# Two reorderings in a two-block kernel: gates ahead in the mixer tail, last keys and scores in the differential mixer

## The edit

In the mixer tail the order of gates and the banks change: gates 0, 2 and 3 are computed before merge 24 waits for the sum so far, then gate 1, each in a bank of its own, and the conversion of the third weight unit is put before the delta rule's output. In the differential mixer VectorE rotates the last keys before it waits for the exponential of lambda and prepares the gains, ScalarE takes that exponential before the first value copy, the low part of unit 11 comes after the first mask, and TensorE issues the scores of the unit after next behind the transposes instead of ahead of the value projection.

```diff
--- before.py
+++ after.py
@@ -136,15 +136,24 @@
         STEPS.append(("merge_rest", 20 + c))
 STEPS += [("merge_rest", 22), ("b_end",)]
 _put(("b_uw",), [("tail_hi", 0), ("tail_hi", 1), ("tail_hi", 2)])
-_put(("b_o", 3), [("tail_lo", 0), ("tail_lo", 1)])
-STEPS += [("y_parts",), _MERGE[23], ("tail_lo", 2), _MERGE[24], ("tail_hi", 3), ("tail_lo", 3), _MERGE[25], ("tail_hi", 4),
-          ("out_parts", 0), ("tail_lo", 4), _MERGE[26], ("out_parts", 1), _MERGE[27], ("tail_hi", 5), ("out_parts", 2), ("tail_lo", 5), _MERGE[28],
+_put(("b_o", 3), [("tail_lo", 0), ("tail_lo", 1), ("tail_lo", 2)])
+STEPS += [("y_parts",), _MERGE[23], ("tail_hi", 3), ("tail_lo", 3), _MERGE[24], ("tail_hi", 4), _MERGE[25], ("tail_lo", 4),
+          ("out_parts", 0), _MERGE[26], ("out_parts", 1), ("tail_hi", 5), _MERGE[27], ("out_parts", 2), ("tail_lo", 5), _MERGE[28],
           ("tail_hi", 6), ("out_parts", 3), ("tail_lo", 6), _MERGE[29], ("tail_hi", 7), ("out_parts", 4), ("tail_lo", 7),
           _MERGE[30], ("out_parts", 5), _MERGE[31], ("out_parts", 6), ("out_parts", 7), ("tail_hi", 8), ("tail_hi", 9), ("tail_lo", 8), ("tail_lo", 9), ("angles",), ("sines",)]
 
 
 TAIL = 24
 TAIL_PLACE = 1, 3, 2, 0, 1, 2, 3, 0, 2, 1
+TAIL_GATE_UNIT = 0, 2, 3, 5
+TAIL_BRANCH_UNIT = 1, 4
+TAIL_BANKS = 0, 1, 4, 5, 2, 3, 0, 1
+
+
+def merge_bank(k):
+
+    return TAIL_BANKS[k - TAIL] if k >= TAIL else k % 2
+
 
 
 def ada_source(A, k):
@@ -1158,47 +1167,51 @@
                 j = marks["tail"].index(n)
                 return [w.rearrange("p (m n) -> p m n", n=wide) for w in (tail_hi[TAIL_PLACE[j]], w_lo[:, n % R, :])]
 
-            def split_gate(bank, d, g):
-
-                g = tail_weights(g, 256)
+            def split_gate(d):
+
+                g = tail_weights(marks["tail"][TAIL_GATE_UNIT[d // 2]], 256)
                 for c in range(DT):
-                    mm3(P[:, bank, 0:S], [part[:, c, (d % 2) * 128:(d % 2) * 128 + 128] for part in g], (xm_hi[:, c, :], xm_lo[:, c, :]),
+                    mm3(P[:, TAIL_BANKS[d], 0:S], [part[:, c, (d % 2) * 128:(d % 2) * 128 + 128] for part in g], (xm_hi[:, c, :], xm_lo[:, c, :]),
                         start=c == 0, stop=c == DT - 1)
 
-            def split_merge(bank, d, g, w):
-
-                if d != 1:
-                    split_gate(bank, d, g)
+            def tail_merge(d):
+
+                if d >= 6:
+                    pe.wait_ge(sem("merged"), TAIL + d - 5)
                 if d == 0:
+                    pe.wait_ge(sem("merged"), TAIL - 1)
+                    for ahead in (0, 2, 3):
+                        split_gate(ahead)
                     pe.wait_ge(sem("merged"), TAIL)
-                    split_gate(1 - bank, 1, g)
-                w = tail_weights(w, 512)
-                if d == 0:
+                    split_gate(1)
                     t.see("xm")
+                elif d >= 4:
+                    split_gate(d)
+                w = tail_weights(marks["tail"][TAIL_BRANCH_UNIT[d // 4]], 512)
                 for c in range(4):
-                    x = mm3(P[:, bank, S:2 * S], [part[:, c, (d % 4) * 128:(d % 4) * 128 + 128] for part in w],
+                    x = mm3(P[:, TAIL_BANKS[d], S:2 * S], [part[:, c, (d % 4) * 128:(d % 4) * 128 + 128] for part in w],
                             [y_parts[:, h, c, :] for h in range(2)], start=c == 0, stop=c == 3)
                 t.tell(x, "branch_psum")
 
             def begin_merge(k):
 
                 n, d = BRANCH_ORDER[k // DT], k % DT
-                if d == 0 and k < TAIL:
+                if d == 0:
                     pe.wait_ge(sem("y%d" % n), 4 if n == 2 else 1)
                 if k < 2:
                     pe.wait_ge(sem("proj_out"), t.sent["proj"] - 1 + k)
                 if d % 2 == 0:
-                    held["g"] = tail_unit() if k >= TAIL else take().rearrange("p (m n) -> p m n", n=256)
+                    held["g"] = take().rearrange("p (m n) -> p m n", n=256)
                 if d % 4 == 0:
-                    held["w"] = tail_unit() if k >= TAIL else take().rearrange("p (m n) -> p m n", n=512)
-                if k >= 2 and k != TAIL + 1:
+                    held["w"] = take().rearrange("p (m n) -> p m n", n=512)
+                if k >= 2:
                     pe.wait_ge(sem("merged"), k - 1)
 
             def p_merge(k):
+                if k >= TAIL:
+                    tail_merge(k - TAIL)
+                    return
                 begin_merge(k)
-                if k >= TAIL:
-                    split_merge(k % 2, k % DT, held["g"], held["w"])
-                    return
                 merge_part(k, 0, DT + 4)
 
             def merge_part(k, first, last):
@@ -1256,6 +1269,8 @@
                     if step in pe_steps:
                         pe_steps[step](*which)
                 t.see("b_read")
+                unit[0] += 6
+
                 def out_rows(k, i):
 
                     if k == 1:
@@ -1720,8 +1735,6 @@
                 pe.wait_ge(sem("turned"), t.sent["turn"])
                 for n, (i, hg) in enumerate(units):
                     if n + 2 < len(units):
-                        scores(n + 2)
-                    if n + 2 < len(units):
                         values(n + 2)
                     if n == 7:
                         pe.wait_ge(sem("s_read"), 8)
@@ -1735,6 +1748,8 @@
                             x = pe.transpose(P[:, 2, (2 * k + j) * 128:(2 * k + j) * 128 + 128],
                                              pr_d[:, k, j * 128:j * 128 + 128], ident[:, :])
                     t.tell(x, "pt")
+                    if n + 2 < len(units):
+                        scores(n + 2)
                     pe.wait_ge(sem("pt_out"), t.sent["pt"])
                     pe.wait_ge(sem("proj_out"), values_from + n + 1)
                     for k in range(2):
@@ -1982,7 +1997,7 @@
                 if k >= 2:
                     act.wait_ge(sem("merged"), k - 1)
                 a.see("branch_psum")
-                f(sg[:, k % 2, :], P[:, k % 2, 0:S], ACT.Tanh, "sg", scale=0.5)
+                f(sg[:, k % 2, :], P[:, merge_bank(k), 0:S], ACT.Tanh, "sg", scale=0.5)
 
             def a_tail_hi(j):
 
@@ -2280,9 +2295,9 @@
                     turned([dst[:, 0:4, r], dst[:, 4:8, r]])
 
                 a_project(n, {12: lambda: head_columns(0, qT_d), 13: lambda: head_columns(1, qT_d), 14: lambda: high(unit[0], (11,))})
-                values_out(0)
                 a.see("lam_in")
                 f(st[:, 56:58], st[:, 56:58], ACT.Exp, "lam_exp")
+                values_out(0)
                 for i in range(2):
                     head_columns(i, kT_d)
                 def head_roots(hg, fn):
@@ -2682,7 +2697,7 @@
                 v.see("sg")
                 if d % 2:
                     v.mark("unit_used", d % 4 // 2 + 1)
-                p = P[:, k % 2, S:2 * S]
+                p = P[:, merge_bank(k), S:2 * S]
                 if k < DT:
                     stt(merged[:, d, :], sg[:, k % 2, :], 1.0, p, ALU.add, ALU.mult, "merged")
                 else:
@@ -3178,6 +3193,10 @@
                 lam = lamb[:, :].rearrange("p (a b c) -> p a b c", a=2, b=2)
                 tt(h[:, 0, 0:128].rearrange("p (a c) -> p a c", a=2), lam[:, :, 0, :], lam[:, :, 1, :], ALU.mult)
                 v.done(dve.tensor_reduce(st[:, 56:58], h[:, 0, 0:128].rearrange("p (a c) -> p a c", a=2), AX.X, ALU.add), "lam_in")
+                for i in range(2):
+                    dve.wait_ge(sem("proj_out"), proj_before[0] + 15 + i)
+                    apply_rope(i, D + 512, 8)
+                    v.mark("roped")
                 v.see("lam_exp")
                 tt(st[:, 58:59], st[:, 56:57], st[:, 57:58], ALU.subtract)
                 ts(st[:, 58:59], st[:, 58:59], LAM_INIT, None, ALU.add)
@@ -3186,14 +3205,10 @@
                 split_shift(sub + 1)
                 v.done(dve.memset(hid[:, 0, 0:128], 0.0))
                 copy(hid[:, 0, 128:256], causal_neg[:, :])
-                for i in range(2):
-                    dve.wait_ge(sem("proj_out"), proj_before[0] + 15 + i)
-                    apply_rope(i, D + 512, 8)
-                    v.mark("roped")
-                low(unit[0], (11,))
                 ts(st[:, 59:60], cols[:, V_SUB:V_SUB + 1], 1.0 - LAM_INIT)
                 mask = hid[:, 0, 128:256], hid[:, 0, :]
                 masked_rows(0, 0, mask[0], bigs_d)
+                low(unit[0], (11,))
                 for n in range(8):
                     i, hg = n // 4, n % 4
                     kw = 128 * (i + 1)
```

## The program it belongs to

```python
merged = sum(sigmoid(x @ w_in[:, gate_n]) * (y_n @ w_branch[n]) for n in branches)
out = merged @ w_out
```

```python
q = apply_rope(proj[..., :B_QK].reshape(B, S, 2, B_HEADS, B_HEAD_DIM), cos, sin)
k = apply_rope(proj[..., B_QK:2 * B_QK].reshape(B, S, 2, B_HEADS, B_HEAD_DIM), cos, sin)
v = proj[..., 2 * B_QK:].reshape(B, S, B_HEADS, B_V_DIM)
lam_val = (jnp.exp(jnp.sum(lam32[0] * lam32[1])) - jnp.exp(jnp.sum(lam32[2] * lam32[3])) + lam_init)
s = jnp.einsum('btchd,bschd->bchts', q_b, k32) * scale      # causal
p = jax.nn.softmax(s, axis=-1)
a = p[:, 0] - lam_val * p[:, 1]
o = rmsnorm(jnp.einsum('bhts,bshe->bthe', a, v32), subln_g) * (1.0 - lam_init)
```

## The kernel as it stood

| | us |
|---|---|
| time, median of 3 runs (2012.7 to 2013.3) | 2012.97 |
| the profiled execution's own time | 2022.09 |
| its span in the trace | 2020.4 |
| TensorE busy (matmul) | 1907.1 (94%) |
| VectorE busy | 1402.4 (69%) |
| ScalarE busy | 977.2 (48%) |

### Profiler output for the unedited kernel

How to read it: one execution, slowest core, us unless ns; L and a number is a source line. 1 busy time by engine, 2 the same in 40 slices (tenths; PEclk the granted TensorE clock), 3 DMA queues, 4 the chain that set the end, 5 groups by cost and what they waited for, 6 DMA issues and landing times.

```text
span 2020.4 us, 30004 instructions
## 1 busy us (share of the span) xinstructions
PE 1907.1 (94%) x11911; PEld 1638.2 (81%) x11911; DVE 1402.4 (69%) x1912; ACT 977.2 (48%) x1392; POOL 80.7 (4%) x173
## 2 busy tenths in 40 slices
PE   8999999989899999997999987999999999789998
PEld 7988787869488888876999873799989999648997
DVE  3873453636789889797787784587869876646755
ACT  4664401224477777774433545433454445464333
POOL 7000000000000000000000000000000000000000
PEclk9999999989899999997999988999999999899999
DMA  8543432116989999994888630499669957226653
GB/s 247 162 147 126 146 105 84 42 44 249 377 313 355 333 324 355 350 348 161 298 305 292 207 128 21 167 333 326 216 228 325 324 197 242 77 88 210 229 187 105
DMA packets 218567, 442.97 MB, mean 219 GB/s; under 512 B 12940, under 2 KB 163750, under 8 KB 201040
## 3 DMA queue, kind: packets, MB, share of 16 engines
q1 hardware_dynamic: 211888, 424.70, 60.9%
q0 software_dynamic: 6560, 16.63, 2.5%
HBM read 440.16 MB, written 1.14 MB: 218 GB/s over the span
## 4 chain that ended last, share of the span: by engine, by line
PE 66%; DVE 7%; ACT 5%; DMA 2%; issue 1%; SPq 0%; DVEq 0%; ACTq 0%
PE P L810 65%; ACT merged L1772 1%; DVE w_lo L2396 1%; DVE h L2349 1%; ACT w_hi L1806 1%; DVE xs L2349 1%; DMA ring<-in_w_up 1%; DMA ring<-in_ffn_w_up 1%; ACT sparse_slot L1772 1%; ACT proj L1772 1%; ACT st L1772 1%; DVE w_lo L2838 0%; PE P L1431 0%; DVE merged L2342 0%; DMA ring<-in_w_gate 0%
## 5 line engine op out<-in xcount | busy, mean ns | idle before, releaser
L810 PE MATMUL P<-x_parts,w_hi 128*128 128x256 f32 x2496 | 448.4, 282 | 2.7 <-DVE w_lo L2396 2.7
L2396 DVE TENSOR_TENSOR w_lo<-ring,w_hi 128x1024 fp32r<-128x1024 f32 x302 | 352.5, 1220 | 79.4 <-ACT w_hi L1806 78.8
L810 PEld LDWEIGHTS P<-x_parts,w_hi 128*128 128x128 f32 x2496 | 386.2, 188 | 14.2 <-issue 5.2
L810 PE MATMUL P<-w_hi,x_parts 128*128 128x256 f32 (+2 forms) x1504 | 372.6, 334 | 8.6 <-DVE w_lo L2838 4.4
L810 PE MATMUL P<-x_parts,w_lo 128*128 128x256 f32 x1248 | 350.4, 281 | 0.0
L1806 ACT ACTIVATE w_hi<-ring 128x1024 fp32r<-128x1024 f32 x302 | 299.3, 1051 | 99.6 <-DMA ring<-in_ffn_w_down 65.7
L2838 DVE TENSOR_TENSOR w_lo<-ring,w_hi 128x1024 fp32r<-128x1024 f32 x240 | 280.7, 1221 | 32.1 <-ACT w_hi L2045 29.5
L810 PEld LDWEIGHTS P<-w_hi,x_parts 128*128 128x128 f32 x1504 | 256.9, 190 | 43.9 <-issue 12.3
L2045 ACT ACTIVATE w_hi<-ring 128x1024 fp32r<-128x1024 f32 x240 | 240.7, 1052 | 90.1 <-DMA ring<-in_w_up 32.9
L810 PEld LDWEIGHTS P<-x_parts,w_lo 128*128 128x128 f32 x1248 | 235.1, 188 | 0.0
L810 PE MATMUL P<-w_lo,x_parts 128*128 128x256 f32 (+2 forms) x752 | 232.4, 331 | 0.0
(11 more groups left out here) (507 smaller groups left out, 2740.4 us busy)
## 6 DMA issues: line engine op xcount, KB each, us to landing
mod_w<-in_ada_w SPq DMA_DIRECT2D x52, 1024.0 KB, 10.9
ring<-in_ffn_w_up SPq DMA_DIRECT2D x44, 1024.0 KB, 9.9
ring<-in_ffn_w_down SPq DMA_DIRECT2D x44, 1024.0 KB, 5.2
ring<-in_w_in SPq DMA_DIRECT2D x40, 1024.0 KB, 5.8
ring<-in_w_gate SPq DMA_DIRECT2D x40, 1024.0 KB, 5.3
ring<-in_w_up SPq DMA_DIRECT2D x40, 1024.0 KB, 5.3
ring<-in_w_down SPq DMA_DIRECT2D x40, 1024.0 KB, 5.4
ring<-in_ffn_w_gate SPq DMA_DIRECT2D x40, 1024.0 KB, 5.6
```

The costliest lines, as they stand in the source:

```text
L810: return pe.matmul(o, l, r, start=start, stop=stop, **kw)
L2396: dve.tensor_tensor(w_lo[:, slot, c:c + half], ring[:, slot, c:c + half], w_hi[:, slot, c:c + half].bitcast(F32), ALU.subtract).then_inc(s ...
```

## Measured

The edit saved 0.65% of the run time.

| | before | changed |
|---|---|---|
| time, median (4 runs each) | 2013.13 us | 2000.53 us |
| range | 2012.7 to 2018.5 | 1998.97 to 2005.0 |
| the profiled execution's own time | 2022.09 us | 2005.0 us |
| its span | 2020.4 us | 2003.3 us |
| matmul busy | 1907.1 us | 1897.9 us |

The ratio is 0.9935, 95% interval 0.9912 to 0.9958: 12.6 us less by the medians.

A forecast was written before the change was run, and what follows sets the result against it. TensorE was taken to set the end in both changed places, with idle time made by order. 5.5 us (tail) + 9 us (before the loop) - 1 us (loop) = 13.5 us, from 2013.0 to 1999.5 us, range 1995.0 to 2006.5 us.

The forecast's parts named there:

- The tail, 5.5 us: Mixer tail: three gates ahead of the merge wait remove 3.0 us of wait and 2.5 us of slow matmuls.
- the second term: Mixer tail: the gate after the wait runs at full clock instead of half, saving 2.5 us.
- Before the loop, 9 us: Differential mixer: rotating the last keys first saves TensorE 7.7 us of wait and 1.5 us of clock, about 9 us.
- The clock term: Differential mixer, before the head loop: 1.5 us saved because the key transposes no longer run slowly.
- The loop, minus 1 us: Head loop: moving scores behind the transposes is a net loss of 1 us.
- six filled waits: Head loop: scores fill TensorE's 0.81 us wait for transposed weights six times, gaining some 5 us.
- a serial loop of TensorE and VectorE: Head loop, units of 256 keys: VectorE waits longer for scores, 6.8 us a unit against 5.8 to 6.5 us.
- The weight stream would move with the tail.: Behind the mixer: the weight stream should move with the mixer tail; no size of its own.
- The way to be slower: Head loop: TensorE idles enough per unit to halve its clock over some 45 us, giving 2020 us; chance 0.02 slower.

## Looking back

### Why the prediction was right in the sum, and where a term was off

The forecast was 1999.5 us from 5.5 us in the mixer tail, 9 us before the head loop and 1 us lost in it. Measured were 2000.53 us against 2013.13 us, a ratio of 0.9935 (0.9912 to 0.9958), and 2003.38 us in a second measurement (0.9953, 0.9936 to 0.9971). The forecast gain of 13.5 us stands against 12.6 us in the first and 9.5 us (5.8 to 12.9 us) in the second, so that the first came so near is partly luck.

The main cause of the gain is that two holes of TensorE were closed by order alone. In the differential mixer the last keys no longer wait behind a 6.16 us stall of VectorE for one tiny exponential and behind the gains (another 4.0 us): the key transposes came 7.8 us earlier, and the second mask 9.9 us. Little of the stall was the exponential itself. ScalarE had first waited 3.16 us for the product of a value copy ahead of it, then loaded a table in 1.28 us, and the exponential took 0.20 us. In the mixer tail three gates run in the time in which the delta rule's output is finished: its last merge came 5.4 us earlier. With only these two parts, the scores in their old place, the kernel took 1999.45 us, 13.9 us below the kernel before by the ratio. What each of the moves in the differential mixer brings (the keys ahead, the exponential ahead of the value copy, the low part behind the first mask) is not shown, since they were only tried together.

**The tail, 5.5 us.** The kernels with the new tail have their last merge 34.4 to 35.1 us behind the delta rule's output, where the old tail needs 39.99 and 40.06 us when the clock falls. The forecast was 3.0 us of wait and 2.5 us of slow matmuls. The sum was right for that case, but the second term was taken as certain. An execution with the old tail and the same 3.00 us wait kept a granted clock of 1.00, and its last merge came at 38.28 us. So by the last merge the new order is worth 3.7 us without any fall of the clock (38.28 - 34.55), and the fall another 1.7 us (39.99 - 38.28). Where the fall happens, its cost is the 2.5 us forecast: from the start of the tail's first gate until the first branch product was done TensorE took 14.76 us with it and 12.21 us without. The execution without the fall lost 0.56 us of its lead again to a later wait for VectorE's merge. So the sum holds for executions in which the clock falls; how often it falls there in the timed runs is not known.

**Before the loop, 9 us.** The forecast was 7.7 us of wait and 1.5 us of clock. It was 9.9 us at the second mask (21.65 against 11.78 us behind the sum that feeds the exponential). The wait was sized right: the key transposes came 7.8 us earlier. The clock term was too small: from these transposes to the scores of the second unit TensorE took 8.72 us before and 6.45 us after, 2.3 us less, with transposes of 1.03 us instead of 1.97 us and a granted clock of 1.00 over the first 14 us (before 0.78). The low part of one weight unit, now behind the first mask, added nothing: the second mask started right behind it, 1.08 us after the start of its scores, where it had been 0.85 us before. The sum, the second unit's scores and its mask before, then the last two after:

```profile
1720.33 0.29 DVE L3180 TENSOR_REDUCE st<-h 128x2 f32<-128x128 f32 x1
...
1741.13 0.72 PE L810 MATMUL P<-w_hi_slot,rowbc 64*128 64x128 f32 x8
...
1741.98 0.69 DVE L2349 SCALAR_TENSOR_TENSOR proj<-P,hid 128x512 f32<-128x512 f32 x1 [3.78 <-PE P L810]
```

```profile
1721.83 0.72 PE L819 MATMUL P<-w_hi_slot,rowbc 64*128 64x128 f32 x8
...
1722.91 0.68 DVE L2364 SCALAR_TENSOR_TENSOR proj<-P,hid 128x512 f32<-128x512 f32 x1
```

**The loop, minus 1 us.** The forecast set a gain from six filled waits against a serial loop of TensorE and VectorE, and took the loop as a small loss. The mechanism was right: a wide unit's transposes stood 6.9 us apart (6.8 us forecast), because its scores hang on the transposes of the unit two before it and VectorE waits 1.7 to 1.9 us for them. Up to the weights of the seventh unit this cost 4.0 us (49.39 us with the moved scores, 45.40 us with the early keys alone). Then 3.2 us came back, since the last unit's weights followed 2.66 us behind the seventh's and not 5.88 us: ScalarE began that unit's exponentials 2.8 us behind its mask, not 6.0 us. At the weights of the eighth unit 0.8 us was lost, at the first normalization 1.2 to 1.8 us. This term was undersized, and the timed loss of the moved scores alone is larger still, 4.8 us (2.6 to 7.3 us). In its trace 1.4 us of that are there at the first normalization, and 3.1 us come behind it, where the output projection ran slower; the same 3.0 us came in an execution whose differential mixer was the old one, so they are not shown to be an effect of the order. How much of the timed loss is order stays open. At the last normalization the changed kernel (76.13 and 77.12 us) and the one with the scores put back (77.38 us) hardly differ, and in the whole the medians of 2003.38 and 1999.45 us have ratios whose intervals overlap.

**The weight stream would move with the tail.** It did, and neither gained nor lost: the stretch between the two mixers took 1211.8 to 1217.6 us in eight executions, in kernels with the old tail (1213.4 to 1216.6 us) as in those with the new; the changed kernel itself took 1211.8 us once and 1217.6 us once. These 5.8 us are no effect of the change, and 4.8 us of them are why the first two spans differ by 17.1 us and not by less. The start varies too: the delta rule's output came at 441.4 to 449.0 us in the eight traces. One place where the difference arises is the end of the experts: what took the 60 us from 905 us before took the 58 us from 899 us after (256 and 254 matmuls recorded). Windows inside it, before and after, where TensorE was busy 9.84 us in each, but for 40 matmuls at a clock of 0.50 and for 66 at 0.72:

```profile
935.00:950.00 15.00, 9.84 (x40) 8.60 (x40) 11.53 (x18) 3.88 (x9) 1.05 (x2) 0.50 0.01 2
```

```profile
929.00:944.00 15.00, 9.84 (x66) 9.35 (x66) 11.73 (x18) 4.44 (x9) 1.05 (x2) 0.72 0.02 8
```

**The way to be slower** that the forecast named was a clock halved in every unit of the loop. It did not come: the granted clock was 1.00 from the second mask to the weights of the seventh unit. It came behind the 4.08 us wait at the end, where the windows after read:

```profile
1760.00:1765.00 5.00, 1.42 (x7) 1.19 (x8) 4.17 (x14) 3.00 (x9) 0.00 (x0) 0.84 0.27 92
1765.00:1770.00 5.00, 5.00 (x12) 2.79 (x11) 0.44 (x1) 2.49 (x3) 0.00 (x0) 0.50 0.00 0
```

The next value product took 2.07 us there, 1.16 us at full clock.

### What to carry to other kernels

Look for an in-order engine that waits for something tiny while urgent work stands behind it in its list; moving the wait back can win the stall and what other engines then start earlier (here 6.16 us of stall and 4.0 us of gains stood ahead of the keys, and TensorE came to them 7.8 us earlier). Before filling a short wait with work that another engine needs, follow who waits for that work: here six waits of 0.8 us were filled, and a serial loop of 6.9 us a unit came in place of one of 5.8 to 6.5 us. Compare traces from shared events, stage by stage: the totals of two executions of the same instructions differed by more than several of the parts that were to be found.

### What the runs showed of the hardware

The same wait of 3.0 us in the same instructions was followed by a granted clock of 0.50 (the 1.2 GHz level) over 5 us in two executions (24 matmuls in 5.00 us) and by 1.00 (2.4 GHz) in a third (43 matmuls in 5.00 us). In the same way a wait of 3.47 us ahead of the seventh value product was followed by a product of 1.16, 1.45, 2.07, 2.08 and 2.08 us in five executions. So one trace does not tell what such a wait costs, and a term for the clock needs a chance beside its size. The Trainium skill, "TensorE: Matmul & The Clock Gate", section "Part 1: The HAM clock gate", says that the clock has an idle and a busy state at these two levels, and that the number of slow matmuls at the start of a kernel changes from run to run of the same kernel. The traces agree on the two levels, and show such a change in the middle of a kernel too: slow matmuls behind the 3.0 us wait in two executions, none in the third.

The clock also gives back what order gains, or does not: the output projection's first 16 matmuls took 7.13 us in three of the eight traces, 8.54 us in two and 10.2 us in three. With the changed order they took 7.13 us once and 8.54 us once. The two kernels with the early keys and the scores in their old place reached the first normalization earlier than the changed kernel (61.57 and 61.44 us against 63.23 us) and were at 75.88 and 77.38 us at the last, against 76.13 us.
